# Stick-breaking attention: T = (1 + E) E' as one scalar-and-tensor instruction of VectorE

### What is the reference?

```python
z = jnp.einsum('bhqd,bhkd->bhqk', qb, kb) * inv_sqrt_d
...
mask = kpos < qpos
log_beta = jax.nn.log_sigmoid(z)
log_1m_beta = jnp.where(mask, log_beta - z, 0.0)
suffix = lax.cumsum(log_1m_beta, axis=3, reverse=True) - log_1m_beta
a = jnp.where(mask, jnp.exp(log_beta + suffix), 0.0)
outs.append(jnp.einsum('bhqk,bhkd->bhqd', a.astype(vb.dtype), vb))
```

### What does the change do?

F is no longer made. T is one instruction of VectorE that adds the scalar 1.0 to E and multiplies by E'. Its wait is for the clip. The wait that guards a buffer of the ring DLb (that TensorE has read it, s_m1) moves from F to D, the first instruction that now writes the buffer. The new instruction stands where the product stood, at the end of the step; the add stood ahead of the multiplication by P.

```diff
                 if 0 <= u < n:
                     c0 = c0_of(u)
-                    X, F = Xb[:, u % NX, :, :, c0:TT], DLb[:, u % NL, :, c0:TT]
+                    X = Xb[:, u % NX, :, :, c0:TT]
                     w.wait_ge(s_E, u + 1)
                     e.tensor_scalar(out=X, in0=X, scalar1=EMAX, scalar2=None, op0=ALU.min).then_inc(s_min, 1)
                 if 0 <= v < n:
                     Xv = Xb[:, v % NX, :, :, c0_of(v):TT]
+                    if v >= NL:
+                        w.wait_ge(s_m1, v - NL + 2)
                     w.wait_ge(s_T, v + 1)
                     e.tensor_tensor(out=DLb[:, v % NL, :, c0_of(v):TT], in0=Xv[:, 1], in1=Xv[:, 0], op=ALU.add).then_inc(s_D, 1)
                 part(plan.first[s])
                 part(plan.early[s])
-                if 0 <= u < n:
-                    if u >= NL:
-                        w.wait_ge(s_m1, u - NL + 2)
-                    w.wait_ge(s_min, u + 1)
-                    e.tensor_scalar(out=F, in0=X[:, 0], scalar1=1.0, scalar2=None, op0=ALU.add).then_inc(s_F, 1)
                 if 0 <= s < n:
...
                 part(plan.second[s])
                 part(plan.main[s])
                 if 0 <= u < n:
-                    w.wait_ge(s_F, u + 1)
-                    e.tensor_tensor(out=X[:, 1], in0=X[:, 1], in1=F, op=ALU.mult).then_inc(s_T, 1)
+                    w.wait_ge(s_min, u + 1)
+                    e.scalar_tensor_tensor(out=X[:, 1], in0=X[:, 0], scalar=1.0, in1=X[:, 1], op0=ALU.add, op1=ALU.mult).then_inc(s_T, 1)
```

More of the change, by code:

```diff
@@ L392, in build_nc @@
         s_zg, s_kev = sem("s_zg"), sem("s_kev")
-        s_min, s_F, s_T, s_D, s_A, s_oz = (sem("s_" + k) for k in ("min", "F", "T", "D", "A", "oz"))
+        s_min, s_T, s_D, s_A, s_oz = (sem("s_" + k) for k in ("min", "T", "D", "A", "oz"))
         s_st, s_prepA, s_g, s_oA = sem("s_st"), sem("s_prepA"), [sem("s_g%d" % g) for g in range(4)], sem("s_oA")
```

### Where does the old version spend its time?

How to read it: one execution, slowest core, us unless ns; L and a number is a source line. 1 busy time by engine, 2 the same in 40 slices (tenths; PEclk the granted TensorE clock), 3 DMA queues, 4 the chain that set the end, 5 groups by cost and what they waited for, 6 DMA issues and landing times.

```text
span 1153.0 us, 19271 instructions; the slowest of 8 cores (1141.7 to 1153.0 us)
## 1 busy us (share of the span) xinstructions
PE 970.0 (84%) x6112; PEld 408.8 (35%) x6112; DVE 905.2 (79%) x1531; ACT 780.2 (68%) x935; POOL 99.4 (9%) x108
## 2 busy tenths in 40 slices
PE   0357989889899897887998998989989999887786
PEld 0023434334344443332433433433434334332222
DVE  0633598578745745899999999999999999978886
ACT  0213533323554333989998998999999999976883
POOL 0013121111145200000000000000000000000000
PEclk9988999889999998999999999999999999999998
DMA  8979964455122012001002002010020020101013
GB/s 212 222 177 171 224 168 133 126 180 181 56 37 38 1 19 38 1 17 22 2 1 38 1 1 38 2 22 16 2 38 1 1 38 1 19 1 74 25 49 146
DMA packets 27442, 73.13 MB, mean 63 GB/s; under 512 B 2128, under 2 KB 2128, under 8 KB 27344
## 3 DMA queue, kind: packets, MB, share of 16 engines
q1 hardware_dynamic: 19904, 48.83, 13.7%
q0 software_dynamic: 7440, 23.07, 11.6%
HBM read 84.47 MB, written 8.39 MB: 81 GB/s over the span
## 4 chain that ended last, share of the span: by engine, by line
PE 46%; ACT 16%; DVE 14%; issue 12%; DMA 8%; SPq 1%; POOL 1%; DVEq 0%; ACTq 0%; POOLq 0%
PE ps L656 10%; PE ps L618 8%; ACT scratch_sb L878 5%; PE ps L563 4%; PE ps L693 4%; PE ps L627 4%; PE ps L569 4%; ACT scratch_sb L868 4%; PE ps L724 3%; ACT scratch_sb L863 3%; DMA xT_sb<-modT 3%; PE ps L707 3%; DMA xn_sb<-modT 3%; PE ps L730 2%; PE ps L685 2%
## 5 line engine op out<-in xcount | busy, mean ns | idle before, releaser
L878 ACT ACTIVATE scratch_sb<-ps 128x2048 bf16<-128x2048 f32 (+1 forms) x160 | 274.1, 1713 | 51.8 <-PE ps L730 27.9
L618 PE MATMUL ps<-xn_sb,wch_sb 128*128 128x512 bf16 x768 | 184.5, 384 | 20.9 <-DVE scratch_sb L981 6.4
L656 PE MATMUL ps<-xn_sb,scratch_sb 128*128 128x512 bf16 x768 | 178.1, 383 | 3.3 <-DVE scratch_sb L1047 3.3
L1106 DVE TENSOR_TENSOR scratch_sb<-scratch_sb 128x2048 bf16<-128x2048 bf16 (+1 forms) x160 | 177.6, 1110 | 4.0 <-ACT scratch_sb L863 3.7
L868 ACT ACTIVATE scratch_sb<-scratch_sb 128x1024 bf16<-128x1024 bf16 (+1 forms) x160 | 157.7, 986 | 0.0
L863 ACT ACTIVATE scratch_sb<-ps 128x1024 bf16<-128x1024 f32 (+1 forms) x160 | 151.3, 945 | 8.9 <-PE ps L693 8.9
L1090 DVE TENSOR_SCALAR scratch_sb<-scratch_sb 128x2048 bf16<-128x2048 bf16 (+1 forms) x160 | 101.4, 634 | 34.4 <-ACT scratch_sb L878 34.3
L618 PEld LDWEIGHTS ps<-xn_sb,wch_sb 128*128 128x128 bf16 x768 | 69.1, 98 | 123.1 <-issue 54.5
L693 PE MATMUL ps<-scratch_sb,cst_sb 128*128 128x512 bf16 (+1 forms) x320 | 89.5, 361 | 23.9 <-ACT scratch_sb L868 23.0
L656 PEld LDWEIGHTS ps<-xn_sb,scratch_sb 128*128 128x128 bf16 x768 | 75.0, 98 | 93.2 <-issue 6.6
L724 PE MATMUL ps<-scratch_sb 64*128 64x512 bf16 (+1 forms) x640 | 91.1, 362 | 15.1 <-ACT scratch_sb L878 15.1
(11 more groups left out here) (92 smaller groups left out, 1205.3 us busy)
## 6 DMA issues: line engine op xcount, KB each, us to landing
xn_sb<-modT SPq DMA_DIRECT2D x40, 512.0 KB, 4.6
xT_sb<-modT SPq DMA_DIRECT2D x24, 512.0 KB, 13.8
wch_sb<-wB POOLq DMA_DIRECT2D x16, 512.0 KB, 6.8
xT_sb<-xT SPq DMA_DIRECT2D x3, 2048.0 KB, 27.6
scratch_sb<-wA POOLq DMA_DIRECT2D x12, 512.0 KB, 14.9
outT<-xT_sb SPq DMA_DIRECT2D x3, 2048.0 KB, 7.2
wch_sb<-wA POOLq DMA_DIRECT2D x4, 512.0 KB, 12.7
xT_sb<-xT POOLq DMA_DIRECT2D x1, 2048.0 KB, 20.1
```

Of the source, the lines that this page charges most:

```text
L618: m = e.matmul(bank(t), lhsT=wch[:, buf, kc, g * 128:(g + 1) * 128], rhs=xn[:, t.tt, kc, :], start=(kc == 0), stop=(kc == 7))
L656: i = e.matmul(ps[:, (4 * k + gi) % 6, :], lhsT=WCH(j)[:, kc, g * 128:(g + 1) * 128], rhs=xn[:, tt, kc, :], start=(kc == 0), stop=(kc == 7))
L878: e.activation(out=Xb[:, u % NX, :, :, c0:TT].rearrange("p a b c -> p (a b) c"), in_=ps[:, 0:4, c0:TT], func=AF.Exp, scale=0.125).then_inc ...
L1106: e.tensor_tensor(out=Xs, in0=Xs, in1=Pb[:, s % 2, None, :, c0s:TT].to_broadcast([128, 2, 2, TT - c0s]), op=ALU.mult).then_inc(s_A, 1)
```

### What were the times without the change?

| | |
|---|---|
| time, median of 3 | 1156.67 us (1156.16 to 1250.0) |
| profiled execution, its time | 1154.57 us |
| span of its slowest core | 1153.0 us |
| spans of its 8 cores | 1141.7 to 1153.0 us |
| TensorE busy | 970.0 us (84%) |
| VectorE busy | 905.2 us (79%) |
| ScalarE busy | 780.2 us (68%) |
| GpSimd busy | 99.4 us (9%) |

### What was predicted before the run?

The prediction took attention as bound by VectorE and ScalarE together, with VectorE becoming the wall: 24.7 + 1.4 = 26 us more VectorE work, about half counted, gave 1170 us, with 1151 to 1186 us 8 times in 10.

### What happened to the run time?

The kernel now needs 0.85% more time.

The kernel takes 1167.11 us (median of 5 runs) where the one before takes 1156.16 in the same comparison: a ratio of 1.0085, 95% interval 1.0056 to 1.0113. That is about 10 us slower. Two of these five executions (1201 and 1252 us), and one of the kernel before (1250 us), fell in a slower state that both kernels meet; the ratios in this document leave such executions out. In a later comparison the same kernel took 1167.75 us against 1158.12, a ratio of 1.0082 (1.0060 to 1.0103).

The account below looks back on a forecast made before the run.

Parts of the forecast that it names:

- The rate: VectorE's new instruction for T: the f32 rate, about one nanosecond per element, was expected on bf16 too.
- The sum on VectorE: VectorE in attention: 193 ns more per full unit (128), 43 ns per half one (32), 26 us more work.
- The price of 1292 ns per full unit: New VectorE instruction on 1024 elements: 1292 ns, against 417 for the add and 682 for the product it replaces.
- How much of it shows: Attention: VectorE becomes the wall, part hides in waits for ScalarE; about half of 26 us counted, giving 1170 us.
- The share of one half: Attention: about half of the 26 us of added VectorE work was counted as kernel time.
- The earlier multiplication by P: VectorE's step: with the add ahead of it removed, this multiplication starts earlier, which helps a little; no size given.
- The buffer guard that moved to D: The buffer wait moving from F to D was said not to be a binding one.
- The other side: New instruction at the product's bf16 rate: 45 us of VectorE saved, some 20 let through, 1137 us; faster by over 2%: 0.08.

Follow-up runs that it names:

- the second filler: Kernel before plus 215 unread adds of 208 bf16 elements, after the product on 128 full units and after the multiplication by P on 87: 1163.93 us, ratio 1.0058.

### Why the prediction held, and which of its terms were off

The main cause of the loss is shown: the instruction with scalar and tensor product handles bf16 at about one nanosecond per element, where the product that it replaces takes half of one, so one pass of 1219 ns takes more of VectorE than the two of 417 and 682 ns. In the attention stretch, read from the first D = T + E to the last, VectorE is busy 24 us longer, and it was the engine with the least slack. Small adds of the old kind whose result nobody reads (a filler), put on the kernel before, 23 us in all, made that stretch 6.5 us longer; the change makes it 8.2 us longer. With an add and a plain product put at the new instruction's place, the kernel took 1159.29 us against 1158.25, and with the new instruction put at the add's old place 1165.74, so where the instruction stands is at most a small part of the 10 us.

**The rate.** The prediction took the rate of the f32 instructions of this kind, about one nanosecond per element, over to bf16, and that held: 1219 - 686 = 533 ns for 512 elements. This was the step that decided the direction. Its ground was thin: the rate came from two lines that do different work, and other f32 lines of the kind in the same trace take 906 and 947 ns for 512 elements and not 745. The Trainium skill, on the page "VectorE: DVE Perf Modes", section "What auto-detection actually checks", says that the engine takes two elements at once if every tensor is 16-bit with step 1, in the modes that firmware enables for the instruction; its table "The perf-mode tier table" lists the plain product at that rate and has no row for this instruction. The plain product agrees (266 ns for 512 elements); the new instruction, on the same 16-bit tensors, did not run at that rate here.

**The sum on VectorE.** The prediction counted 26 us more VectorE work, from differences of durations; the trace shows 24 us of busy time in the stretch. The agreement is luck, two errors that cancel. The price of 1292 ns per full unit came from an instruction on f32 that also sums its result; the one measured here takes 1219, and the differences of durations would then give only 128 x 0.12 = 15 us. But durations overlap: the removed add of 417 ns held the queue for 0.33 us, the product of 682 ns for 0.60, and the new instruction of 1219 ns holds it for 1.14. Taking an instruction away saves the distance to the next start, not its duration. By the distances alone the change would cost about 28 us. The trace has 24, because an instruction with a wait behind it counts with its whole duration, and that happens less often now: in the stretch of one core VectorE falls idle behind 55 of 159 products before and behind 33 of 159 of the new instructions after.

**How much of it shows.** The prediction let half of the 26 us through, 13 us, to 1170; the measured kernel takes 1167.11, about 10 us more than before. The mechanism was right: VectorE comes closer to being the wall (busy 640.6 of 671.3 us of the stretch where it was 616.8 of 663.1), and its waits, above all the one for ScalarE's exponential, take up the rest, VectorE's idle time there falling from some 46 to 30 us. The share of one half was a guess and was worked out from nothing; in the stretch 8.2 of 24 us show, a third. Nor is the price a fixed share: 18 us of filler lengthened the stretch by 3.3 us, 5.3 us more of it by another 3.2, with VectorE's idle time at 32 and then 29 us. That fits waits that run out, but the second filler also stood in part at another place, and no run separates the two.

**The earlier multiplication by P.** The prediction had this help a little. It does not: an add and a plain product put at the end of the step made the stretch 0.8 us longer than before, and the new instruction put back ahead of the multiplication by P made it 1.4 us shorter than the change. This is a small effect, and why the later T costs more than the earlier multiplication by P brings is not shown. The buffer guard that moved to D was said not to bind, and D shows 0.1 us of idle time before and after.

**The other side.** The prediction said that an instruction at the product's rate would save 45 us of VectorE and bring the kernel to 1137 us. The saving came out and its worth did not: a plain product in the new instruction's place, which leaves out the 1 +, took 44.8 us off VectorE and gave 1153.36 us against 1158.25. That the saving came out is luck too: it was worked out from differences of durations with 745 ns for the new instruction, and the product took 689. VectorE then waits 56.0 us for the exponential where it waited 33.6, and ScalarE's waits ahead of that exponential for TensorE's results shrink only from 49.8 to 45.4 us. So even at the product's rate the fusion would have been worth about half a per cent.

**What stays open.** With nearly the same busy time on VectorE the change took 3.8 us more than the kernel before with 23 us of filler, and the executions of the two tell them apart. One to one and a half of these are the place; the rest is not explained, and by the traces it lies outside the stretch, in which the two differ by 1.7 us. Nor is it shown why 8.2 us in the stretch are about 10 us in the time.

### What carries over to other kernels?

Fusing two element-wise instructions pays only if the fused one holds the queue shorter than those it replaces, and one instruction less is no sign of it: here an add at a quarter of a nanosecond per element and a product at half of one held it 0.93 us together, and one pass at a nanosecond 1.14. Price such a change by the distance between starts in a timeline, since durations of neighbours overlap and each instruction removed takes its overlap with it. And where two engines are both busy over 90%, as here, expect only part of a difference on one of them in the time: a third of the 24 us that the change added, and a seventh of the 45 us that the plain product took off; the rest came out of waits or turned into them.

### What did the runs show of the hardware that was not expected?

- The bf16 instruction with scalar and tensor product took 1219 ns for 1024 elements and 686 ns for 512; the plain bf16 product took 682 and 416.
- Neighbouring VectorE instructions overlap by some 80 to 90 ns: 1219 ns of duration and 1.14 us to the next start, 0.42 and 0.33, 0.69 and 0.60. A scalar add of 208 bf16 elements, 213 ns long in its row, held the queue only 0.12 us:

```profile
L1116 DVE TENSOR_SCALAR scratch_sb<-scratch_sb 128x208 bf16<-128x208 bf16 x160 | 34.1, 213 | 0.0
```

  34.1 us of summed durations put only 18.1 us on the engine's busy time.
